# Sample attention with one 128-key meta tile, the decode of the linear attention three slabs sooner, the head norm spread over six slabs

### What is the reference?

```python
def swa_sample(q, k, v, meta_k, meta_v, win_k, win_v, sinks):   # 8 batches, 16 heads, head size 64
    s_win = einsum('bqkgd,bskd->bkgqs', q, kw) - slopes * dist      # 128 window keys of the batch
    s_meta = einsum('bqkgd,bskd->bkgqs', q, meta_k)                  # 16 meta keys of the same batch
    p = sink_softmax(concatenate([s_meta, s_win], -1), sinks)
    return (einsum('bkgqs,bskd->bqkgd', p[..., :N_META], meta_v)
            + einsum('bkgqs,bskd->bqkgd', p[..., N_META:], vw))

# GLA, one token for each sample, 4 heads, state (128, 256): S_t = diag(a_t) S_{t-1} + k_t^T v_t, o_t = q_t S_t
def gla_branch_out(o, r, onorm, w_o):
    of = o * rsqrt(mean(o * o, axis=-1) + EPS) * onorm      # over the 256 values of a head
    return (of * silu(r)) @ w_o
```

### What does the change do?

The sample queries meet the meta keys of all eight batches in one tile of 128 keys; a bias of -1e36 outside the diagonal blocks of 16 takes the place of the separate products. The scores widen from 144 to 256 columns. The sample values come from the transposes of 128 token columns that slab 10 has anyway, and are split there (`v_split` with all 128 partitions). The slabs 8 to 35 form one loop: the decode takes e = 21 to 28, and the head norm is spread over e = 29 to 35 with the two squares of a head added on VectorE first. In that loop the next selector stands behind the weight split on ScalarE, where before it stood at the head of the iteration.

```diff
+DECODE, NORM = 21, 30
@@ GpSimd @@
-            pool.dma_start(bias_s, t["c_bias_s"]).then_inc(bias_loaded, 16)
...
+            pool.dma_start(bias_s[:, 0:WIN], t["c_bias_s"][:, 0:WIN]).then_inc(bias_loaded, 16)
             pool.dma_start(kT_win[:, :, :, 0:WIN], t["kT_cache"]).then_inc(kwin_loaded, 16)
+            for b in range(NS):
+                pool.dma_start(v_meta_s[NM * b:NM * b + NM], t["v_meta"][:, b]).then_inc(vmeta_loaded, 16)
...
+            own = bias_s[:, WIN:]
+            pool.memset(own, 0.0).then_inc(bias_fill, 1)
...
+            pool.affine_select(own, own, [[-NM, NS], [0, NM]], ALU.is_ge, -1e36, base=0, channel_multiplier=1).then_inc(bias_fill, 1)
...
-            pool.wait_ge(swa_pe, 1)
-            pool.dma_start(v_meta_s, t["v_meta"]).then_inc(vmeta_loaded, 16)
@@ ScalarE @@
+            for e in range(8, 36):
                 half, b = GATE_A + e // 2, e % 2
+                u = e - DECODE
+                if 0 <= u < NS:
+                    decay_state(u)
                 split_hi(half + 1, b, KD)
...
                 if e == 10:
                     for q in range(2):
                         value_rows(0, q)
                     key_rows(0)
+                    act.wait_ge(nv_zero, 1)
+                    sample_values_hi()
...
+                if 0 <= u < NS - 1:
+                    pick_token(u + 1)
+                if 0 < u <= NS:
+                    token_out(u - 1)
+                if u == NS:
+                    head_squares()
+                if e == NORM:
+                    head_roots()
+                if e > NORM + 1:
+                    branch_hi(e - NORM - 2)
                 act.wait_ge(bank_free, 2 * half + b + 1)
...
-            for u in range(NS):
-                half, b = GATE_B + u // 2, u % 2
-                if u + 1 < NS:
-                    pick_token(u + 1)
-                act.wait_ge(s0_loaded[u % 3], 16 * (u // 3 + 1))
-                for h in range(GH):
-                    act.activation(S0[:, u % 3, h], ...).then_inc(n_decay, 1)
...
-                split_hi(half + 1, b, KD)
@@ VectorE @@
+            def head_sums():
+                dve.wait_ge(s0_stored[1], 16 * 3)
+                for h in range(GH):
+                    dve.wait_ge(on_sq, h + 1)
+                    sq2 = osq[h // 2]
+                    dve.tensor_tensor(osum[:, h], sq2[:, h % 2 * 2], sq2[:, h % 2 * 2 + 1], ALU.add).then_inc(on_add, 1)
...
+            for e in range(8, 36):
...
+                if 0 <= u < NS:
+                    token_state(u)
                 dve.wait_ge(slab_done, 2 * half + b + 1)
...
                 split_lo(half + 1, b, KD)
...
                 if e in (12, 17, 20):
                     new_state((12, 17, 20).index(e))
-                if e >= 16:
+                if 16 <= e < 24:
                     silu_r(e - 16)
+                if e == NORM - 1:
+                    head_sums()
+                if e in (NORM, NORM + 1):
+                    for g in range(2):
+                        head_inverse(2 * (e - NORM) + g)
...
+                    gated_norm(e - NORM)
+                if e > NORM + 1:
+                    branch_lo(e - NORM - 2)
+                    if e - NORM < GH:
+                        gated_norm(e - NORM)
@@ TensorE @@
-                            last = pe.matmul(bank[3][0:NM, cols], kT_meta[:, g, b, :], q_pad[:, b, 8 * g:8 * g + 8], start=True, stop=True)
+                    for g in range(2):
+                        last = pe.matmul(bank[3][:, 0:P].rearrange("p (b h) -> p b h", b=NS)[:, :, 8 * g:8 * g + 8],
+                                         kT_meta[:, g].rearrange("p b k -> p (b k)"), q_pad[:, :, 8 * g:8 * g + 8],
+                                         start=True, stop=True)
...
-                            last = pe.matmul(bank[2][:, cols], v_meta_s[:, b, g * P:(g + 1) * P], pTs_meta[:, cols], start=False, stop=True)
+                    for g in range(2):
+                        heads = slice(8 * g, 8 * g + 8)
+                        last = pe.matmul(bank[2][:, 0:P].rearrange("p (b h) -> p b h", b=NS)[:, :, heads], v_meta_s[:, g * P:(g + 1) * P],
+                                         pTs_meta.rearrange("p (b h) -> p b h", b=NS)[:, :, heads], start=False, stop=(g == 1))
...
+                    if DECODE < e <= DECODE + NS:
+                        for n in range(8):
+                            decode_outputs(e - DECODE - 1, n)
+                    if e == NORM:
+                        head_norms()
...
-            pe.wait_ge(g_vtok, 6)
-            pe.wait_ge(g_S, 10)
-            for j in range(8):
-                last = pe.transpose(bank[4 + j // 4][0:NS, (j % 4) * P:(j % 4 + 1) * P], proj[:, GV + j, NP_:TR], ident[:])
-            last.then_inc(nv_tr, 1)
+            def broadcast_values(u):
+                pe.wait_ge(n_pick, u + 1)
+                if u == 0:
+                    pe.wait_ge(nv_lo, 2)
+                    pe.wait_ge(g_S, 10)
+                else:
+                    pe.wait_ge(n_state, 4 * u)
+                for q in range(2):
+                    last = pe.matmul(bank[4 + q][:], pick[:, u % 2], v_split[:, 512 * q:512 * q + 512], start=True, stop=True)
+                last.then_inc(n_vbc, 1)
...
+            def head_norms():
+                pe.wait_ge(n_oT, NS)
+                pe.wait_ge(n_state, 4 * NS)
+                for g in range(GH):
+                    pe.wait_ge(on_add, g + 1)
+                    pe.matmul(bank[2 + g][:, 0:TR], ones[:], osum[:, g], start=True, stop=True).then_inc(on_sum, 1)
+
+            for e in range(8, 36):
+                if DECODE <= e < DECODE + NS:
+                    broadcast_values(e - DECODE)
+                slab(GATE_A + e // 2, e % 2, KD, x, TR, beside=work_between(e))
```

More of the change, by code:

```diff
@@ L183, in by_block @@
             return b.unsqueeze(3).broadcast_to([P, GH, n // (2 * h), h])
[L185 to L189, removed]
+        S0 = [at(o, GH, DV) for o in (2112, 3136, 5280)]
+        osq = [proj[:, 0:4, 0:TR], at(5280, 4, TR)]
+        ostd, ors, osum = at(4224, GH, TR), at(2112, GH, TR), at(3168, GH, TR)
+        ow, rsum = at(5280, 4, TR), proj[:, 0:4, 0:TR]
         gb_n, sigb, m1, m2 = (at(5184 + TR * i, TR) for i in range(4))
@@ L228, in build_layer @@
             "g_kt", "g_vt", "g_ktok", "g_vtok", "g_kv", "g_S", "g_o", "g_oT"))
-        state_out, nv_tr, nv_zero, nv_hi, nv_lo = (
-            sem(n) for n in ("state_out", "nv_tr", "nv_zero", "nv_hi", "nv_lo"))
+        state_out, nv_zero, nv_hi, nv_lo, pick_fill, pick_made = (
+            sem(n) for n in ("state_out", "nv_zero", "nv_hi", "nv_lo", "pick_fill", "pick_made"))
         s0_loaded = [sem(f"s0_loaded{i}") for i in range(3)]
@@ L237, in build_layer @@
         r_done = sem("r_done")
-        on_sq, on_sum, on_std, on_rs, on_w, on_g, ohi_done, olo_done = (
-            sem(n) for n in ("on_sq", "on_sum", "on_std", "on_rs", "on_w", "on_g", "ohi_done", "olo_done"))
+        on_sq, on_add, on_sum, on_std, on_rs, on_w, on_g, ohi_done, olo_done = (
+            sem(n) for n in ("on_sq", "on_add", "on_sum", "on_std", "on_rs", "on_w", "on_g", "ohi_done", "olo_done"))
         sigb_done, m_step, merged_done, mhi_done, mlo_done = (
@@ L349, in _ @@
                                    channel_multiplier=-1).then_inc(mask_fill, 1)
+            pool.memset(pick_scale[:], 0.0).then_inc(pick_fill, 1)
+            for i, row in enumerate((32 + NS, 96 + NS)):
+                pool.wait_ge(pick_fill, i + 1)
+                pool.affine_select(pick_scale[:], pick_scale[:], [[-1, NS]], ALU.not_equal, 1.0, base=-row,
+                                   channel_multiplier=1).then_inc(pick_fill, 1)
             def zero_acc(r):
@@ L389, in _ @@
                 pool.dma_start(v_win[WIN - 1:WIN, b, :], v_new[b:b + 1, :]).then_inc(vwin_loaded, 16)
+            own = bias_s[:, WIN:]
+            pool.memset(own, 0.0).then_inc(bias_fill, 1)
+            pool.wait_ge(bias_fill, 1)
+            pool.affine_select(own, own, [[-NM, NS], [0, NM]], ALU.is_ge, -1e36, base=0, channel_multiplier=1).then_inc(bias_fill, 1)
+            pool.wait_ge(bias_fill, 2)
+            pool.affine_select(own, own, [[NM, NS], [0, NM]], ALU.is_ge, -1e36, base=NM - 1,
+                               channel_multiplier=-1).then_inc(bias_fill, 1)
             pool.wait_ge(knew_done, 2)
@@ L406, in store_state @@
                 pool.wait_ge(n_o, u + 1)
-                pool.dma_start(t["state_s"][u], S0[:, u % 3]).then_inc(s0_stored[u % 3], 16)
-            pool.wait_ge(g_chunk, 1)
-            pool.dma_start(S0[:, 0], t["state_in"][0]).then_inc(s0_loaded[0], 16)
+                pool.dma_start(t["state_s"][u], S0[u % 3]).then_inc(s0_stored[u % 3], 16)
+            for b, (last_use, n) in enumerate(((g_chunk, 1), (g_o, 2), (g_kv, 3))):
+                pool.wait_ge(last_use, n)
+                pool.dma_start(S0[b], t["state_in"][b]).then_inc(s0_loaded[b], 16)
             pool.wait_ge(g_S, 10)
```

(193 more changed lines are left out.)

51 lines of the change are left out of this document (19 added, 32 removed).

### What did one profiled run look like?

The page is one execution under the profiler, slowest core; times in us unless marked ns, Lnnn a source line. Parts: engine busy times, 40 slices in busy tenths (PEclk is TensorE's granted clock), DMA queues, the critical chain, the costliest instruction groups (busy, mean ns, idle before and its releaser), DMA issues.

```text
span 2379.9 us, 45022 instructions
## 1 busy us (share of the span) xinstructions
PE 2335.3 (98%) x18348; PEld 2302.7 (97%) x18348; DVE 1290.0 (54%) x1435; ACT 913.1 (38%) x935; POOL 165.7 (7%) x190
## 2 busy tenths in 40 slices
PE   8999999999999999999998989999999999999997
PEld 8999999999999999889998989999999999999997
DVE  6555554555555745554445565655555555555555
ACT  5333333333333434445234533443333333333332
POOL 0000000000000600001000120220000000000017
PEclk9999999999999999998899999999999999999999
DMA  5445444544544544335234545454455455545444
GB/s 204 174 152 183 176 160 161 191 161 159 188 163 158 183 163 160 109 127 191 95 132 181 203 149 179 175 179 176 174 177 192 176 170 192 183 161 195 177 171 147
DMA packets 66870, 401.56 MB, mean 169 GB/s; under 512 B 8530, under 2 KB 11218, under 8 KB 31456
## 3 DMA queue, kind: packets, MB, share of 16 engines
q1 hardware_dynamic: 61712, 385.73, 46.2%
q0 software_dynamic: 4032, 13.74, 1.7%
q10 hardware_dynamic: 1056, 1.08, 0.1%
HBM read 391.24 MB, written 9.27 MB: 168 GB/s over the span
## 4 chain that ended last, share of the span: by engine, by line
PE 95%; DVE 2%; ACT 1%; issue 1%; POOL 1%; DMA 0%; DVEq 0%; SPq 0%; ACTq 0%; POOLq 0%
PE bank L1226 30%; PE bank L1232 30%; PE bank L1227 30%; ACT w_hi L458 1%; DVE w_lo L799 1%; PE bank L1445 1%; PE bank L1365 0%; POOL scratch L433 0%; PE bank L1558 0%; PE bank L1363 0%; PE bank L1431 0%; PE bank L1430 0%; PE bank L1411 0%; DVE scratch L1136 0%; PE bank L1569 0%
## 5 line engine op out<-in xcount | busy, mean ns | idle before, releaser
L458 ACT ACTIVATE w_hi<-raw 128x2048 fp32r<-128x2048 f32 (+1 forms) x404 | 705.6, 1746 | 1274.5 <-PE bank L1232 1231.3
L799 DVE TENSOR_TENSOR w_lo<-raw,w_hi 128x2048 fp32r<-128x2048 f32 (+1 forms) x404 | 844.5, 2090 | 469.5 <-ACT w_hi L458 469.5
L1226 PE MATMUL bank<-x_hi,w_hi 128*128 128x264 f32 (+1 forms) x3440 | 886.0, 292 | 1.0 <-DVE x_lo L1165 1.0
L1227 PE MATMUL bank<-x_lo,w_hi 128*128 128x264 f32 (+1 forms) x3440 | 878.2, 289 | 0.0
L1226 PEld LDWEIGHTS bank<-x_hi,w_hi 128*128 128x128 f32 x3440 | 652.2, 190 | 11.6 <-issue 7.1
L1227 PEld LDWEIGHTS bank<-x_lo,w_hi 128*128 128x128 f32 x3440 | 652.1, 190 | 0.1
L1226 PE MATMUL bank<-y_hi,w_hi 128*128 128x264 f32 (+1 forms) x2368 | 597.8, 287 | 6.4 <-DVE y_lo L1124 5.9
L1227 PE MATMUL bank<-y_lo,w_hi 128*128 128x264 f32 (+1 forms) x2368 | 596.2, 287 | 0.0
L1232 PE MATMUL bank<-x_hi,w_lo 128*128 128x264 f32 (+1 forms) x3440 | 469.8, 288 | 0.0
L1226 PEld LDWEIGHTS bank<-y_hi,w_hi 128*128 128x128 f32 x2368 | 446.8, 189 | 7.7 <-DVE y_lo L1124 7.1
L1227 PEld LDWEIGHTS bank<-y_lo,w_hi 128*128 128x128 f32 x2368 | 447.5, 189 | 0.0
(11 more groups left out here) (252 smaller groups left out, 905.1 us busy)
## 6 DMA issues: line engine op xcount, KB each, us to landing
raw<-in_w_in SPq DMA_DIRECT2D x176, 1024.0 KB, 4.8
raw<-in_w_out SPq DMA_DIRECT2D x128, 704.0 KB, 4.1
raw<-in_w_proj SPq DMA_DIRECT2D x52, 1024.0 KB, 4.8
raw<-in_w_merge SPq DMA_DIRECT2D x32, 1024.0 KB, 4.8
raw<-in_w_o SPq DMA_DIRECT2D x16, 1024.0 KB, 4.8
scratch<-in_state_in POOLq DMA_DIRECT2D x8, 512.0 KB, 6.1
out_state_s<-scratch POOLq DMA_DIRECT2D x8, 512.0 KB, 5.3
hT<-in_xT SPq DMA_DIRECT2D x4, 560.0 KB, 7.3
```

The lines of the kernel that those rows point to most:

```text
L458: act.activation(w_hi[:, b, 0:kt * P], raw[:, b, 0:kt * P], ACT.Copy).then_inc(hi_split, 1)
L799: dve.tensor_tensor(w_lo[:, b, 0:kt * P], raw[:, b, 0:kt * P], w_hi[:, b, 0:kt * P].bitcast(F32), ALU.subtract).then_inc(lo_split, 1)
L1226: pe.matmul(out, w, x[0][:, k, 0:T], start=(k == ks[0]), stop=False)
L1227: pe.matmul(out, w, x[1][:, k, 0:T], start=False, stop=False)
```

### What were the times without the change?

| what | value |
|---|---|
| time of the profiled execution | 2381.69 us |
| its span | 2379.9 us |
| TensorE busy | 2335.3 us (98%) |
| VectorE / ScalarE / GpSimd busy | 1290.0 / 913.1 / 165.7 us |
| mean granted clock of TensorE | 0.987 |
| longest wait of TensorE in the decode (L1569, for the split values) | 7.8 us |
| wait of TensorE at L1500 (start 1231.3 us, for the value rows on ScalarE, L654) | 2.4 us |
| wait of TensorE for the last parts of the head norm (L1124), in 3 pieces | 5.9 us |
| a slab with nothing beside it (for example 1357.75 to 1363.62 us) | 5.87 us |
| two selectors (L704) on ScalarE | 0.68 us |
| head sums (L1583, L1584), 16 instructions, 1350.29 to 1353.65 us | 3.4 us |
| state output tiles of one token (L1558), 16 instructions back to back | 1.68 us |

### What was expected?

TensorE was taken to bound the kernel (98% busy); 24 us saved against 30 us lost made it 6 us slower, less about 1 us for a longer full clock: 2386 us, range 2374 to 2393.

### Faster or slower?

Run time stayed within half a per cent, down by 0.38%.

The changed kernel takes 2371.75 us (median of 6 runs, 2371.03 to 2373.66) against 2381.63 us before (median of 6 runs, 2378.88 to 2382.07): 9.9 us less, ratio 0.9962 with a 95% interval of 0.9952 to 0.9972. Its profiled execution took 2372.25 us, with a span of 2370.5 us; the mean granted clock rose from 0.987 to 0.992.

A forecast was written before the change was run, and what follows sets the result against it.

The forecast's parts named there:

- The attention blocks save 9 us, at 0.22 us a product: Sample attention: 28 fewer products in the second block save 6.2 us, wider meta-key products in the first about 3 us.
- GpSimd's eight more loads may delay a weight split by 1 us: GpSimd's eight additional loads might hold up one weight split, a loss of about a microsecond.
- Seven waits of 2.4 us for the selector, 17 us: Decode, tokens 1 to 7: TensorE waits about 2.4 us each for the selector behind ScalarE's weight split, 17 us lost.
- The clock falls behind each of the seven, 12 us: After each selector wait the clock halves for about 3.3 us, losing 1.7 us; seven times, 12 us.
- A wait for the last state update stands ahead of the first broadcast, 6 us: The first broadcast, at slab 21, must wait for the last state update, which ended 5.9 us after slab 20.
- without the old wait of 7.8 us ahead of the decode 3 us net are saved: Eight transposes, the 7.8 us wait and about 2 us of half clock vanish; after the broadcast's wait, 3 us net.
- bunched products save 1.5 us: Decode products bunched in one place instead of spread save about 1.5 us.
- The norm over six slabs gives 8.5 us: Before the first merge slab, spreading the norm over six slabs recovers idle and half-clock time, about 8.5 us.
- the head sums 1.8 us: Half of the head-sum products go, saving 1.8 us.
- Its way to the other side: Strongest route to a faster result: the clock does not fall after the seven short waits, giving 2374 us.

### Why was the prediction wrong?

The prediction was 2386 us, 4 us slower, from 24 us saved and 30 us lost; measured were 2371.75 us, 9.9 us faster. The main cause of the measured outcome is the sample attention, where one tile of 128 meta keys takes the place of many small products: with its edits alone the kernel before fell from 2381.8 to 2370.5 us, 11.3 us. Nearly all of that is the value block, the small products with the window and meta values ahead of the slab e = 8: by the traces it and its slab take 11.6 us less; with 32 products of 16 partitions put back there, the changed kernel took 11.2 us more. The decode stretch (slabs 21 to 31, counted from gate A on) lost 24.4 us by the traces, the norm stretch behind it and one wait in slab 19 (4.2 us) gave back 20.6 us.

- *The attention blocks save 9 us, at 0.22 us a product.* The step that failed first. The value block counted as 28 products fewer at 0.22 us each, 6.2 us; by the traces it gave 11.6 us, and the key block (the products with the window and meta keys, ahead of slab 4) 7.0 us instead of 3. The 0.22 us was the pace of a block that ran mostly at the half clock. In the short block of products on all 128 partitions the clock stayed (it fell right behind it, for 3.4 us against some 17 us before), and the 32 that are left start 0.11 us apart. Putting 32 products back cost 11.2 us with 16 partitions and 7.5 us with 128. An estimate from these rows: of the 11.6 us about 6.2 are number and pace at the full clock, as 64 products at 0.158 us, the pace of 16 and 128 partitions in turn, are 10.1 us against the 3.9 us of the block after. The rest is the clock. That this equals the 6.2 us of the prediction is chance: there it stood for 28 products at a mixed pace.
- *GpSimd's eight more loads may delay a weight split by 1 us.* The loads cost nothing that shows, but the prediction put at nothing what TensorE would run into when it comes sooner: 5.6 us of the attention's gain were given back within three slabs. Two waits (0.8 us for a copy on ScalarE, 2.9 us for the softmax) and a stretch of 3.4 us at the half clock behind them make it up. The trace shows the chain: GpSimd zeroes `k_meta` (the buffer `a_up` of the rows) only when its store of the window values has landed, at 1099.69 us, almost as before (1099.44), ScalarE waits for that ahead of a weight split, VectorE's softmax for ScalarE, and TensorE, now 7 us earlier, for the softmax. Only TensorE came sooner. No run isolates this wait, but the traces show what it makes of the key block's gain: in the kernels with the value products twice and with products of 16 partitions added, which have the same code up to slab 7, the key block lost the full clock for about 6.8 us, and from slab 3 to slab 7 they took 34.7 us, no longer than the 35.6 us of the changed kernel. The view is the timeline after:

```profile
1090.05 0.87 POOL L410 DMA_DIRECT2D out_winv<-proj  x1 [4.75 <-DMA proj<-scratch]
...
1099.69 0.53 POOL L413 MEMSET a_up<- 128x512 f32 x1 [8.78 <-DMA out_winv<-proj]
...
1100.26 0.26 ACT L643 ACTIVATE a_up<-proj 128x64 f32<-128x64 f32 x1 [4.26 <-POOL a_up L413]
...
1111.45 0.47 PE L1448 MATMUL bank<-ident,scratch 128*128 128x128 f32 x1 [2.90 <-DVE scratch L1009]
```

- *Not in the prediction: slab 19.* The one loop puts ScalarE's gate (sigmoid and copy, which wait for VectorE) behind the row copies that TensorE needs. That alone took away a wait of 2.4 us and a stretch at the half clock of 3.4 us; tried by itself on the kernel before it gave 3.7 us (2378.2 us). The prediction had used that very wait as its measure of the clock and had not asked whether the change removes it.
- *Seven waits of 2.4 us for the selector, 17 us.* Right: seven waits, 16.5 us. With the selector ahead of the split they were all gone, and the kernel took 2348.8 us, 22.9 us less. By the time from slab to slab (10.71 against 8.09 us) each wait cost 2.6 us, 18.3 us together, and three falls of the clock the other 4.6 us.
- *The clock falls behind each of the seven, 12 us.* The second failed step. It fell behind three (tokens 1, 2 and 6), about 3.4 us each. Between two takings of a slab's result lie 12.25 us where it fell (1257.67 to 1269.92) and 10.71 us where not (1280.64 to 1291.35): 1.5 us each, under 5 us in all. The Trainium skill, "TensorE: Matmul & The Clock Gate", section "HAM oscillation — how this bites in real kernels", reckons the extra time as half of the throttled time. The trace agrees roughly: 1.5 us for a stretch of 3.4 us. Behind the waits for tokens 1 and 3 (length, busy, granted clock, DMA share, GB/s):

```profile
1249.00:1251.00 2.00, 2.00 (x11) 0.50 0.36 45
...
1273.00:1275.00 2.00, 2.00 (x18) 1.00 0.68 242
```

- *A wait for the last state update stands ahead of the first broadcast, 6 us; without the old wait of 7.8 us ahead of the decode 3 us net are saved, and bunched products save 1.5 us.* The wait is right: 6.0 us; the update still stands behind VectorE's weight split. The two savings were too high in sum: with the selector first, slab 20 to slab 31 took 95.6 us against 94.2 us before, with 3.7 us of moved work in them, so about 2.3 us were saved in place of 4.5. No run parts the two.
- *The norm over six slabs gives 8.5 us and the head sums 1.8 us.* About right, a little low. The waits for the norm's last parts fell from 5.9 to 0.9 us and the clock held. By the traces the stretch gained 16.4 us, of which 1.7 us of output products and 3.4 us of head sums had moved ahead of it, where 2.0 us of head sums stand now. That leaves 11.3 us for the norm and 1.4 us for the head sums. No run has the spread norm alone.

In one line: the prediction was short by 4 us on the attention and by 4 us on slab 19, and took the clock's fall for certain in seven places where it came in three, 7 us too much; the other misses nearly cancel. Its way to the other side, no fall of the clock in the decode and 2374 us, did not give the outcome either: the clock fell three times, and the time was lower.

### What carries over to other kernels?

When a row shows small products at a pace, read the granted clock beside it before multiplying: here the removal also gave the clock back, to the block and to most of the full slabs behind. When two loops are made one, list for every engine what stands ahead of what in each iteration and compare it with the queue of before; here one order, foreseen but left in, cost 22.9 us (the selector behind a split that waits for the running slab), and another, unnoticed, gained 3.7 us. When an engine comes sooner, ask which wait it will then meet. A fall of the clock behind a short wait is no fixed price: count it for a part of the waits.

### What did the runs show of the hardware?

- A TensorE that is busy without a gap can lose the full clock: in the kernel before it was 100% busy from 1120 to 1137 us with a granted clock of 0.66, in a block of products with 8 columns, half of them on 16 partitions. The same instructions can also come through at the full clock: the 32 key products of the changed kernel kept it (3.4 us from first to last start), and in the kernel with the value products twice the same 32, with the same code ahead of them, lost it midway (4.2 us), so a part of such a block's price varies from one execution to another.
- Float32 products of 8 columns with 16 and with 128 partitions of weights, two and two in turn, start 0.158 us apart at the full clock, products with 128 throughout 0.11 us. The Trainium skill, "TensorE: Matmul & The Clock Gate", section "Why this matters for your kernels", has a single matmul on 32 partitions take the time of one on 128. The durations of single products here agree (shortest 251 ns with 16 partitions, 256 ns with 128); the distance between neighbours in this alternation does not. No run has products with few partitions throughout.
- Idle times of TensorE of one length (about 2.35 us, seven times, one in each of seven slabs) drew a fall of the clock three times and none four times. It was three of seven in the profiled execution of each of the four kernels that have these waits: behind tokens 1, 2 and 6 in three of them, behind 1, 3 and 7 in the one with 32 products of 16 partitions added.
